# A loop over six pairs of heads written out in the delta-rule layer

**Trace summary.** The page is one execution under the profiler, slowest core; times in us unless marked ns, Lnnn a source line. Parts: engine busy times, 40 slices in busy tenths (PEclk is TensorE's granted clock), DMA queues, the critical chain, the costliest instruction groups (busy, mean ns, idle before and its releaser), DMA issues. The chain is left out here.

```text
span 4130.4 us, 63117 instructions
## 1 busy us (share of the span) xinstructions
PE 3531.9 (86%) x24117; PEld 2924.5 (71%) x24117; DVE 1767.6 (43%) x3489; ACT 1272.6 (31%) x2606; POOL 571.8 (14%) x428
## 2 busy tenths in 40 slices
PE   6999877999777778878879689998999986889988
PEld 6998643444656557666657588888888875689976
DVE  3545322000055544344333366666666653234452
ACT  3333222211144432322322333333333332233331
POOL 2332000000000002112110011111111111033320
PEclk9999988999687879889989699999999988999999
DMA  4332352221100014234222211111111101243432
GB/s 169 120 120 97 107 210 97 87 83 67 44 1 0 0 60 166 102 135 170 102 94 95 90 48 50 51 45 59 40 52 43 59 22 63 87 143 108 143 106 82
DMA packets 136800, 352.70 MB, mean 85 GB/s; under 512 B 11434, under 2 KB 67290, under 8 KB 133290
## 3 DMA queue, kind: packets, MB, share of 16 engines
q1 hardware_dynamic: 130930, 333.66, 23.4%
q0 software_dynamic: 5696, 16.50, 1.2%
HBM read 302.53 MB, written 64.72 MB: 89 GB/s over the span
## 5 line engine op out<-in xcount | busy, mean ns | idle before, releaser
L437 PE MATMUL r_P<-h_high,r_w_low 128*128 128x260 f32 x1536 | 442.0, 288 | 17.0 <-POOL r_w_low L415 17.0
L437 PE MATMUL r_P<-h_low,r_w_high 128*128 128x260 f32 x1536 | 435.5, 284 | 0.0
L437 PE MATMUL r_P<-h_high,r_w_high 128*128 128x260 f32 x1536 | 435.2, 283 | 0.0
L2174 PE MATMUL g_P<-h_high,g_w_low 128*128 128x260 f32 x1024 | 322.2, 315 | 10.4 <-DVE g_w_low L2558 10.4
L812 PE MATMUL np_Z<-a_w,hT 128*128 128x512 f32 x640 | 292.1, 615 | 26.0 <-DMA a_w<-in_l_w_in 23.4
L437 PEld LDWEIGHTS r_P<-h_high,r_w_low 128*128 128x128 f32 x1536 | 291.0, 189 | 28.3 <-issue 28.3
L415 POOL TENSOR_TENSOR r_w_low<-r_w,r_w_high 128x1024 fp32r<-128x1024 f32 x102 | 243.2, 2386 | 485.2 <-ACT r_w_high L545 485.2
L2174 PE MATMUL g_P<-h_low,g_w_high 128*128 128x260 f32 x1024 | 298.0, 291 | 0.0
L2174 PE MATMUL g_P<-h_high,g_w_high 128*128 128x260 f32 x1024 | 297.5, 291 | 0.0
L437 PEld LDWEIGHTS r_P<-h_high,r_w_high 128*128 128x128 f32 x1536 | 291.2, 190 | 0.0
L437 PEld LDWEIGHTS r_P<-h_low,r_w_high 128*128 128x128 f32 x1536 | 291.0, 189 | 0.0
(11 more groups left out here) (495 smaller groups left out, 6967.7 us busy)
## 6 DMA issues: line engine op xcount, KB each, us to landing
r_w<-in_l_w_in SPq DMA_DIRECT2D x102, 512.0 KB, 5.9
g_w<-in_l_w_in SPq DMA_DIRECT2D x66, 512.0 KB
o_w<-in_l_w_out SPq DMA_DIRECT2D x64, 512.0 KB, 3.7
a_w<-in_l_w_in SPq DMA_DIRECT2D x14, 2048.0 KB
r_state<-in_state_l_ret SPq DMA_DIRECT2D x16, 1024.0 KB, 7.7
out<-r_state SPq DMA_DIRECT2D x16, 1024.0 KB, 4.9
s_B<-in_cache_l_cmp SPq DMA_DIRECT2D x32, 512.0 KB, 5.7
s_A<-in_cache_l_cmp SPq DMA_DIRECT2D x32, 512.0 KB
```

The lines of the kernel that those rows point to most:

```text
L437: end = nc.tensor.matmul(PB[half][:, 0:HALF], wt[:, s, k], h[:, k, parts[half]], start=(k == 0 and wt is w_low), stop=(k == KM - 1 and wt ...
L2174: end = nc.tensor.matmul(PB[half][:, 0:TOK // 2], wt[:, slot, k], h[:, k, parts[half]], start=(k == 0 and wt is w_low), stop=(k == KM - 1 ...
```

**Timings so far.**

| what | value |
|---|---|
| time, median of 3 runs | 4139.91 us (4133.65 to 4142.13) |
| time of the profiled execution | 4132.11 us |
| span of the profiled execution | 4130.4 us |
| granted TensorE clock, mean | 0.907 |
| TensorE matmul busy | 3531.9 us (86%) |
| TensorE weight load busy | 2924.5 us (71%) |
| VectorE busy | 1767.6 us (43%) |
| ScalarE busy | 1272.6 us (31%) |
| GpSimd busy | 571.8 us (14%) |

**Reference program.**

```python
def step(S, inp):
    qi, ki, vi, li, bi = inp
    g = jnp.cumsum(li, axis=-1)
    dec = jnp.exp(jnp.where(tri, g[..., :, None] - g[..., None, :], -jnp.inf))
    kk = jnp.einsum('bhid,bhjd->bhij', ki, ki)
    L = jnp.where(strict, bi[..., :, None] * kk * dec, 0.0)
    rhs = jnp.concatenate([vi * bi[..., None], ki * (bi * jnp.exp(g))[..., None]], axis=-1)
    sol = lax.linalg.triangular_solve(L, rhs, left_side=True, lower=True, unit_diagonal=True)
    u = sol[..., :dv] - jnp.einsum('bhik,bhkv->bhiv', sol[..., dv:], S)
    att = jnp.einsum('bhid,bhjd->bhij', qi, ki) * dec
    o = (jnp.einsum('bhid,bhdv->bhiv', qi * jnp.exp(g)[..., None], S)
         + jnp.einsum('bhij,bhjv->bhiv', att, u))
    gl = g[..., -1:]
    S = (S * jnp.exp(gl)[..., None]
         + jnp.einsum('bhjd,bhjv->bhdv', ki * jnp.exp(gl - g)[..., None], u))
    return S, o
```

**Patch.** The loop of `later` becomes a loop of the host program that writes the kernel: the six iterations, twelve parts, stand one behind the other in each engine's program, and the numbers of the heads, with all that is worked out from them (semaphore values, addresses), are constants in place of register values.

```diff
         def later(eng, part):
 
-            with eng.Fori(1, NPAIR - 1) as p:
+            for p in range(1, NPAIR - 1):
                 part((p, 0), (p - 1, 1), (p, 1))
                 part((p, 1), (p, 0), (p + 1, 0))
             last = NPAIR - 1
```

**After the run.** New time over old: 0.996, so close to no change.

| what | before | after |
|---|---|---|
| median of 6 runs each | 4137.49 us | 4122.22 us |
| lowest and highest | 4133.65, 4150.09 | 4116.94, 4130.29 |
| ratio of after to before, 95% interval | | 0.996 (0.9941 to 0.9978) |
| span of the profiled execution | 4130.4 us | 4115.3 us |
| mean granted TensorE clock | 0.907 | 0.909 |

The kernel became 0.4% faster, 15 us by the medians. Measured a second time, 8 runs against 19 of before, the ratio was 0.9951 (0.9929 to 0.9973).

What follows compares the result with a forecast made beforehand. The prediction took TensorE to bound the layer; 14 us less from five parts behind jumps and 2 us from constants made 16 us less, 4139.9 to 4124 us, 8 times in 10 between 4112 and 4136 us.

Steps and rivals of the forecast that it cites:

- TensorE bounds the layer, and the wait at the jump lies on its path: Changed layer: TensorE busy nearly throughout; five unexplained waits before a part's first level, 12.9 us in all; little given back.
- Each of the five parts behind a jump would shorten from 70.6 to 67.9 us, 14 us in all: Loop parts behind a jump back: become like the part behind the exit, 5 x 2.8 = 14 us less.
- Constants in place of registers would give 2 us: Register instructions ahead of waits: constants save some of them, 2 us, an estimate.
- The longer program would have to be fetched, and TensorE might run dry: Twelve written-out parts: running dry once in each for 2.5 us adds 30 us against 14 saved, 4156 us.
- The reason given: Against running dry: a loop iteration already fetches 8 packets, 0.13 MB; the part behind the exit shows no such wait.

**Why the prediction was right, and which term stays open.**

The main cause of the 15 us is the fetch of code on TensorE behind each jump back of the loop. A part is here TensorE's work from one head's output transpose (line 2333) to the next head's; the loop has twelve, two in each of six passes. Before, the layer's loop jumped back five times, and each time TensorE stood still for 2.5 to 2.9 us between the output transposes at the start of a part and the solve's first matmuls (line 2257), 12.9 us in all. After the change these waits are gone and the twelve parts take 803.2 us in place of 819.6 us. At each of the five borders the queue that brings TensorE's instructions moves one packet of 16 KB just as the wait begins. Here is the last of them (3159 to 3161.66 us before; this is the whole of what moved there):

```profile
DMA packets 1, 0.02 MB, mean 6 GB/s; under 512 B 0, under 2 KB 0, under 8 KB 0
## 3 DMA queue, kind: packets, MB, share of 16 engines
q8 instruction: 1, 0.02, 2.3%
```

Two runs tie the time to TensorE's program. With it alone written out the ratio to before was 0.9945 (0.9927 to 0.9962); with the other four engines' programs alone written out it was 0.9998 (0.9982 to 1.0015), after 0.9975 in a first measurement that is put down to scatter. Two more observations tie the wait to the fetch. With the loop and all its jumps kept, and one instruction more on TensorE that announces the jump back, no packet of instructions came in the later passes and the waits at the jumps were gone; the ratio was 0.9958 (0.9943 to 0.9972), though the twelve parts of its one trace are only 3.1 us shorter than before. And in another loop of the kernel before, in the first retention layer, TensorE jumped back with no packet and no wait.

The Trainium skill, "Runtime: NRT & Kernel Launch", section "Instruction fetch mechanics", says that a taken branch whose target lies outside the two pages then held forces a fetch of the target before execution goes on. The trace agrees as to the stall: 2.5 to 2.9 us and one packet at each of the five jumps. The same section of the Trainium skill and its page "Advanced Engine Details and Errata", section "ISA Cache", put what an engine holds at two blocks of 16 KB, both beside a size of 128 KB for TensorE. In the kernel with the announced jump TensorE ran five passes of a body that the written-out kernel needs about 8 packets for (38 packets in 660 us, and two parts take 134 us) without one packet in 705 us. So it held about eight blocks, as many as 128 KB would be, and far more than two; the measurement decides.

Point by point:

- **TensorE bounds the layer, and the wait at the jump lies on its path.** Right. TensorE is busy for 751 of the 819.6 us of the twelve parts, its waits for other engines stayed as they were (43 us for VectorE ahead of the output transposes both times), and the time of the waits at the jumps came off the end.
- **Each of the five parts behind a jump would shorten from 70.6 to 67.9 us, 14 us in all.** Right as to the wait; what the part becomes without it was taken from one example. After, these five parts took 67.7, 67.8, 66.3, 65.8 and 66.2 us, 19.6 us less. The seven others took 3.2 us more. Together that is 16.4 us less over the twelve parts. The forecast had treated 66.0 and 67.9 us as properties of the two kinds of part (first and second of an iteration), though the trace before has a second part of 68.2 us. They are two states of the same part: the granted clock averages 0.97 in the one and 0.93 in the other, and either kind takes either length once the jumps are gone. Of the 16.4 us, 12.9 us are the waits themselves. The other 3.5 us are what is left of 5.0 us less of matmul time (751.0 to 745.9 us, for the same matmuls) after 1.5 us more of other idle time. The shorter matmul time goes with a mean clock of 0.95 in place of 0.94; that register work has no share in it is not shown.
- **Constants in place of registers would give 2 us.** This term stays open. On the four other engines no gain was measured (0.9998), and a loop of two passes with six parts each, which keeps the registers and has one jump in place of five, had a ratio of 0.9929 (0.9907 to 0.9952), not worse than the written-out kernel. Neither shows a cost of registers, but the intervals reach 6 us or more to either side, too wide for a term of 2 us. The traces leave room for 0.1 to 0.5 us a part, 1 to 6 us over twelve: at a clock of 0.93 the parts of kernels with a register loop on TensorE take 67.9 to 68.2 us, those of the fully written-out ones 67.7 to 67.8 us, and those with TensorE alone written out 67.9 to 68.0 us. No run isolates this.
- **The longer program would have to be fetched, and TensorE might run dry (4156 us if it did in each part).** The program is fetched and TensorE doesn't run dry. The reason given was right, the loop fetched its body in every pass anyway: TensorE's instruction queue moved 67 packets in the layer before and 61 after, and no wait came up in the written-out parts.

The forecast was 4124 us, 16 us less than before, and 4122.2 us was measured, 15 us less. The main term, the wait at the jumps, is what the runs show. That the sum fits to about 1 us is luck: the 3.5 us beyond the waits and the 2 us for constants are smaller than the scatter of single runs (13 us between lowest and highest after), and the second was never measured.

**What to carry to other kernels.**

Look in the waits of the bounding engine for idle time ahead of a loop's first instruction that no semaphore explains, and count it against the number of jumps back. That time, 2.5 us a jump here, is what writing this loop out won in the main, and only on the engine that bounds the stretch; on the four others nothing was measured. Look also at the engine's instruction queue over a few passes: where it moves no packet, as in the first retention layer here, a jump back cost nothing and there is nothing to win. Where the program must stay small, a loop of two longer passes in place of six did no worse (0.9929), and so did the same loop with its jump back announced on TensorE (0.9958).

**What the runs showed of the hardware that was not expected.**

The same part, TensorE's work from one head's output transpose to the next (about 486 matmuls), takes 66 or 68 us in the same execution, according to how long TensorE is granted only half its clock (0.50, the 1.2 GHz level). The low clock comes at the border between parts, where TensorE has just waited 2.2 to 3.3 us for VectorE, and a jump back makes it longer. In the 13 us from the output transpose the mean granted clock was as follows before: with a jump, without one in a part of 67.9 us, and without one in a part of 66.0 us:

```profile
3157.88:3170.88 13.00, 10.54 (x59) 0.62 0.28 86
3294.48:3307.48 13.00, 13.00 (x83) 0.76 0.29 85
3228.49:3241.49 13.00, 12.79 (x92) 0.87 0.28 84
```

With two levels, 0.50 and 1.00, these are 9.9, 6.2 and 3.4 us at half clock. The longer parts have a second such stretch, some 56 us into the part, where the short one has full clock (the same two parts without a jump):

```profile
3350.98:3355.98 5.00, 5.00 (x30) 0.66 0.00 0
3284.99:3289.99 5.00, 5.00 (x43) 1.00 0.18 70
```

During the wait itself no matmul runs and a low clock costs nothing, so a part with a jump is 70.61 - 67.86 = 2.75 us longer than one at 0.93, little more than the wait of 2.5 us, but 4.6 us longer than one at 0.97. Which of the lengths a part gets differs from execution to execution of one kernel: in two executions of the written-out kernel the fourth of the twelve parts took 66.1 and 67.8 us and the fifth 67.8 and 66.1 us. What decides it was not found. Between two kernels without a wait at the jumps the sum over the twelve parts differed by 13 us for this (803.2 us written out, 816.5 us with the announced jump, eleven of whose parts were long). One trace is therefore not enough to size a gain of 15 us; the length of a part at a named clock is.

The loop's body of about 8 blocks of 16 KB was fetched anew in each pass of the kernel before (43 packets in 660 us) and not at all in the later passes of a kernel that differs by one instruction on TensorE, the one that announces the jump back. What decides between the two stays open.
